# Layer 1's conditioning rows by four column tiles, and the first-key one-hot for eight tokens by two tensor operations

### What does this kernel compute?

```python
def ada_params(c, w, b, n):
    m = jax.nn.silu(c) @ w + b                      # 1 x 1024 by 1024 x (n * 1024)
    return [t[:, None, :] for t in jnp.split(m, n, axis=-1)]
...
def peer(h, w_q, sub_keys, u, v):
    q = (ht @ w_q).reshape(t, PEER_HEADS, 2, PEER_HALF)
    sub_scores = jnp.einsum('thpd,hpkd->thpk', q, sub_keys)
    s_top, i_top = lax.top_k(sub_scores, PEER_TOPK)  # 16 of 128 first keys, 16 of 128 second keys
    ...                                              # best 16 of the 256 pairs of each of 8 heads
    gates = jax.nn.softmax(best_s, axis=-1)
    ub = jnp.take(u, ib, axis=0)                     # 128 experts a token, of 16384
    vb = jnp.take(v, ib, axis=0)
    act = jax.nn.gelu(jnp.einsum('td,ted->te', xb, ub))
    return jnp.einsum('te,ted->td', gb * act, vb)
```

### What was edited?

The conditioning products of layer 1 take 32 columns of the repeated `silu(c)` as the stationary operand in place of 128. The eight blocks of the contraction are dealt to four column tiles of the array, each of which sums two of them into its own 32 partitions of the bank. ScalarE copies all 128 partitions, four row sums go through DRAM, and VectorE adds them in `ada_finish`. In the gate windows, the first-key one-hot of eight tokens is one comparison of 128x512 and one multiplication of 128x512, with the gathered row's work between them; it was eight operations of 128x64 ahead of that work. ScalarE's two Relu of 128x512 are one of 128x1024.

```diff
@@ PE: ada_second
-                    row_product(n % 2, wring[:, n % 2]).then_inc(w_used[n % 2], 1)
+                    for k in range(0, KB, CT):
+                        for j in range(CT):
+                            mm = pe.matmul(ps[n % 2][32 * j:32 * j + 32, 0:CW], sB[:, k + j, 0:32], wring[:, n % 2, k + j, :],
+                                           start=(k == 0), stop=(k == KB - CT), tile_position=(0, 32 * j),
+                                           skip_group_check=True)
+                    mm.then_inc(w_used[n % 2], 1)
@@ ACT: ada_second
-                    act.activation(ada_flat[:, n * CW:(n + 1) * CW], ps[n % 2][0:1, 0:CW], ACT.Copy).then_inc(ada_out[1], 1)
+                    act.activation(ada_part[:, n * CW:(n + 1) * CW], ps[n % 2][:, 0:CW], ACT.Copy).then_inc(ada_out[1], 1)
                 act.wait_ge(ada_out[1], N_ADA[1])
-                act.dma_start(ada_raw, ada_flat).then_inc(ld["ada_put"], 16)
-                act.wait_ge(ld["ada_put"], 16)
-                act.dma_start(ada_c[:], ada_raw.rearrange("o (p n) -> (o p) n", p=P)).then_inc(ld["ada_got"], 16)
+                for j in range(CT):
+                    act.dma_start(ada_raw[j:j + 1, :], ada_part[32 * j:32 * j + 1, :]).then_inc(ld["ada_put"], 16)
+                act.wait_ge(ld["ada_put"], 16 * CT)
+                act.dma_start(ada_c[:], ada_raw.rearrange("j (p n) -> p j n", p=P)).then_inc(ld["ada_got"], 16)
@@ ACT: second_hot
-                    for j in range(0, U_TOK, 4):
-                        ins = act.activation(oh2[:, u % 2, j:j + 4, :], oh2[:, u % 2, j:j + 4, :], ACT.Relu,
-                                             scale=-1.0, bias=one)
-                    ins.then_inc(oh2_ok, 1)
+                    act.activation(oh2[:, u % 2], oh2[:, u % 2], ACT.Relu, scale=-1.0, bias=one).then_inc(oh2_ok, 1)
@@ DVE: first_hot, window_gates
-                for j in range(U_TOK):
-                    c = u * U_TOK + j
-                    ins = dve.tensor_scalar(ohg[:, u % 2, j, :], iota_keys[:, w * W_KEYS:(w + 1) * W_KEYS],
-                                            sel_T[:, 0, c:c + 1], sel_T[:, 2, c:c + 1], ALU.is_equal, ALU.mult)
-                ins.then_inc(ohg_ok, 1)
+                keys_w = iota_keys[:, w * W_KEYS:(w + 1) * W_KEYS].unsqueeze(1).to_broadcast([P, U_TOK, W_KEYS])
+                me(dve.tensor_tensor(ohg[:, u % 2], keys_w, sel_cols(0, u), ALU.is_equal))
+
+            def first_hot_gates(u):
+
+                me.sync()
+                dve.tensor_tensor(ohg[:, u % 2], ohg[:, u % 2], sel_cols(2, u), ALU.mult).then_inc(ohg_ok, 1)
...
                     if u > 0:
                         beside(u - 1)
+                    if u < UNITS_G:
+                        first_hot_gates(u)
+                    if u > 0:
                         weigh_acts(L, w, u - 1)
@@ DVE: ada_finish
-                me(dve.tensor_tensor(ada_c[:], ada_c[:], fin_c[:, 0, :], ALU.add))
-                me.sync()
-                me(dve.tensor_tensor(ada_c[:], ada_c[:], fin_c[:, 1, :], ALU.add))
-                me.sync()
-                dve.tensor_tensor(ada_c[:], ada_c[:], fin_c[:, 2, :], ALU.mult).then_inc(ada_ok, 1)
+                me(dve.tensor_tensor(ada_c[:, 0:2, :], ada_c[:, 0:2, :], ada_c[:, 2:4, :], ALU.add))
+                me.sync()
+                me(dve.tensor_tensor(ada_c[:, 0, :], ada_c[:, 0, :], ada_c[:, 1, :], ALU.add))
+                me.sync()
+                for part in range(2):
+                    me(dve.tensor_tensor(ada_c[:, 0, :], ada_c[:, 0, :], fin_c[:, part, :], ALU.add))
+                    me.sync()
+                dve.tensor_tensor(ada_c[:, 0, :], ada_c[:, 0, :], fin_c[:, 2, :], ALU.mult).then_inc(ada_ok, 1)
```

More of the change, by code:

```diff
@@ L81 @@
 W_KEYS = NK // WINDOWS
+CT = 4
 DSLOTS = 3
@@ L154, in bass_trunk @@
         fin_c = sb("fin_c", [P, 3, 64])
-        ada_c = sb("ada_c", [P, 64])
+        ada_c = sb("ada_c", [P, CT, 64])
         amax = sb("amax", [P, 2, NT])
@@ L200, in bass_trunk @@
         act_s = bigf[:, 8 * D:24 * D].rearrange("p (i t) -> p i t", t=DT)
-        ada_flat = bigf[0:1, 8 * D:16 * D]
+        ada_part = bigf[:, 8 * D:16 * D]
         dring = [wring[:, 0].rearrange("p k n -> p (k n)"), wring[:, 1].rearrange("p k n -> p (k n)"),
@@ L887, in dense_experts @@
                     act.wait_ge(ada_ok, 1)
-                    act.dma_start(ada_rows.rearrange("o (p n) -> (o p) n", p=P), ada_c[:]).then_inc(ld["ada_fin"], 16)
+                    act.dma_start(ada_rows.rearrange("o (p n) -> (o p) n", p=P), ada_c[:, 0, :]).then_inc(ld["ada_fin"], 16)
                 selected(L)
@@ L1344, in end_dense, with sel_cols @@
                 dve.wait_ge(x_ffn[L], NT)
+            def sel_cols(row, u):
+                return sel_T[:, row, u * U_TOK:(u + 1) * U_TOK].unsqueeze(2).to_broadcast([P, U_TOK, W_KEYS])
             def first_hot(L, w, u):
@@ L1627 @@
     out = nc.dram_tensor("out_y", (S, D), F32, kind="ExternalOutput").ap()
-    ada_raw = nc.dram_tensor("ada_raw", (1, 8 * D), F32).ap()
+    ada_raw = nc.dram_tensor("ada_raw", (CT, 8 * D), F32).ap()
     ada_rows = nc.dram_tensor("ada_rows", (1, 8 * D), F32).ap()
```

### Where does the old version spend its time?

How to read it: one execution, slowest core, us unless ns; L and a number is a source line. 1 busy time by engine, 2 the same in 40 slices (tenths; PEclk the granted TensorE clock), 3 DMA queues, 4 the chain that set the end, 5 groups by cost and what they waited for, 6 DMA issues and landing times.

```text
span 3742.4 us, 36605 instructions
## 1 busy us (share of the span) xinstructions
PE 3328.5 (89%) x12604; PEld 2379.4 (64%) x12604; DVE 2293.8 (61%) x5084; ACT 780.7 (21%) x1979; POOL 1210.7 (32%) x1028
## 2 busy tenths in 40 slices
PE   7998887799899999999959988899779999969993
PEld 6447565688876666864446567578667666649441
DVE  0215579960986663786651325478698866679667
ACT  1101100000940000740022331110075000039000
POOL 0000123360246663136600000012631366652664
PEclk9999999999579999669969979999956999965997
DMA  8125368896479998479921105257963799984997
GB/s 323 62 80 201 123 237 320 293 382 223 141 269 411 411 411 321 137 252 409 411 93 68 45 25 209 93 186 250 413 218 126 292 411 411 412 331 141 378 410 306
DMA packets 222807, 957.81 MB, mean 256 GB/s; under 512 B 23473, under 2 KB 23729, under 8 KB 189105
## 3 DMA queue, kind: packets, MB, share of 16 engines
q0 software_dynamic: 147456, 536.94, 38.4%
q1 hardware_dynamic: 72224, 404.78, 28.5%
q10 hardware_dynamic: 2962, 13.99, 0.9%
HBM read 953.44 MB, written 2.16 MB: 255 GB/s over the span
## 4 chain that ended last, share of the span: by engine, by line
PE 45%; DMA 25%; DVE 13%; ACT 8%; POOL 5%; issue 4%; DVEq 0%; SPq 0%; ACTq 0%; POOLq 0%
DMA big<-in_v,idx 14%; PE psum L626 12%; PE psum L663 7%; PE psum L636 6%; PE psum L474 5%; DMA big<-in_u,idx 5%; POOL big L1553 5%; PE psum L440 4%; DMA wring<-in_wstream 4%; ACT rows L866 4%; PE psum L386 3%; PE psum L548 2%; ACT rows L870 2%; DVE hs L1312 2%; PE psum L521 1%
## 5 line engine op out<-in xcount | busy, mean ns | idle before, releaser
L1553 POOL DMA_INDIRECT big<-in_u,idx x512 | 608.1, 1188 | 1837.6 <-DVE dots L1302 955.4
L1312 DVE SCALAR_TENSOR_TENSOR hs<-big,dots,hs 128x1024 f32<-128x1024 f32 x512 | 654.1, 1285 | 300.3 <-DMA big<-in_v,idx 298.8
L1553 POOL DMA_INDIRECT big<-in_v,idx x512 | 602.4, 1177 | 660.7 <-DVE hs L1312 452.7
L1302 DVE CUSTOM_DVE_ANT_0 big<-big,hs 128x1024 f32<-128x1024 f32 x512 | 620.1, 1223 | 206.4 <-DMA big<-in_u,idx 198.3
L636 PE MATMUL psum<-wring,big 128*128 128x512 f32 x1376 | 605.7, 596 | 1.6 <-DVE big L1362 1.6
L626 PE MATMUL psum<-hT,wring 128*128 128x256 f32 x2720 | 599.4, 380 | 7.7 <-DMA wring<-in_d 7.7
L626 PEld LDWEIGHTS psum<-hT,wring 128*128 128x128 f32 x2720 | 518.0, 190 | 96.7 <-issue 28.1
L663 PE MATMUL psum<-rows 128*128 128x64 f32 x2048 | 466.4, 423 | 73.7 <-DVE rows L1353 39.7
L663 PEld LDWEIGHTS psum<-rows 128*128 128x128 f32 x2048 | 446.3, 330 | 94.7 <-issue 94.7
L636 PEld LDWEIGHTS psum<-wring,big 128*128 128x128 f32 x1376 | 263.0, 191 | 314.7 <-issue 310.6
L843 ACT ACTIVATE big<-psum 128x512 f32<-128x512 f32 x128 | 76.5, 597 | 1271.0 <-PE psum L626 1271.0
(11 more groups left out here) (175 smaller groups left out, 2337.4 us busy)
## 6 DMA issues: line engine op xcount, KB each, us to landing
wring<-in_wstream SPq DMA_DIRECT2D x116, 1024.0 KB, 4.8
wring<-in_v SPq DMA_DIRECT2D x86, 1024.0 KB, 9.3
wring<-in_d SPq DMA_DIRECT2D x85, 1024.0 KB, 7.9
rows<-in_d SPq DMA_DIRECT2D x43, 1024.0 KB, 8.0
rows<-in_v SPq DMA_DIRECT2D x42, 1024.0 KB, 9.3
big<-in_wfirst SPq DMA_DIRECT2D x8, 1024.0 KB, 22.2
big<-in_u,idx POOLq DMA_INDIRECT x512, 10.7
big<-in_v,idx POOLq DMA_INDIRECT x512, 14.0
```

The lines of the kernel that those rows point to most:

```text
L1302: dve.tensor_tensor_reduce(buf, buf, hs[:, t, :], 1.0, 0.0, ALU.mult, ALU.add, dots[:, t, s:s + 1]).then_inc(g_used, 1)
L1312: dve.scalar_tensor_tensor(total, ring[:, q % RING, :], dots[:, t, s:s + 1], total, ALU.mult, ALU.add).then_inc(g_used, 1)
L1553: pool.indirect_dma_start(ring[:, q % RING, :], None, table, bass.IndirectOffsetOnAxis(ap=idx[:, t, s:s + 1], axis=0)).then_inc(g_got[q % ...
```

### How fast was the old version?

| what | value |
|---|---|
| time, median of 3 runs | 3743.41 us (3735.66 to 3747.96) |
| profiled execution: its own time, its span | 3744.3 us, 3742.4 us |
| busy: PE, DVE, ACT, POOL | 3328.5, 2293.8, 780.7, 1210.7 us |
| 500 to 704 us (layer 1's conditioning rows): PE, DVE, ACT busy | 145.11, 188.28, 12.48 us; clock 0.93, DMA share 0.84 |
| 704 to 935 us (first half of the dense activations, layer 0) | 223.08, 112.93, 20.40 us; clock 0.99, DMA share 0.78 |
| 944 to 1070 us (first window of gates, layer 0) | 116.64, 117.34, 119.54 us; clock 0.50, DMA share 0.47 |
| a unit's eight products (L663) on the chain of waits | 3.66 us, in all four windows |
| first L636 group after the first window, and the next | 10.09 us, 6.87 us |

### Faster or slower?

The kernel now needs 1.5% less time.

The changed kernel took 3689.23 us (median of 4 runs, 3684.38 to 3690.55) beside 3745.68 us for the kernel before (median of 4, 3735.66 to 3751.41). The ratio is 0.9845, with a 95% interval of 0.9821 to 0.9869: 49 to 67 us faster.

The account below looks back on a forecast made before the run. The prediction took conditioning to be bound by buffer landing plus TensorE's hold, with a similar DMA floor, and the windows by ScalarE and TensorE alternating. 38 - 3 + 12 = 47 us faster gave 3697 us, range 3677 to 3727.

Parts of the forecast that it names:

- the two places: Conditioning stage of layer 1 and the gate windows: 38 us less 3 us from the first, 12 us from the second.
- the hold before and after: Conditioning stage: TensorE holds a chunk 3.73 us before; overlapped column tiles cut it to near 1 us, perhaps 1.7 us.
- the floor of the DMA engines: Conditioning stage: the stream's 2.8 us a chunk over the 0.63 left by gathers gives 4.5 us a chunk, 144 us.
- the loss to the clock afterwards: Dense products behind the conditioning stage: they start at a low clock, which gives back 3 us.
- the round of landing and hold: Conditioning stage: 7.9 us landing plus 3.73 us on TensorE; two buffers give 11.8 us for two chunks, 190 us for 32.
- The gain of the stage: Conditioning stage: 150 us expected, a gain of 38 us after a little imperfect overlap.
- The gate windows: Gate windows: one Relu of about 1.15 us brings a unit from 3.82 to 3.73 us, 12 us over 128 units.
- VectorE's saving: Gate windows: VectorE's 1.87 us become about 1.3 us and leave slack; splitting them around the gathered row costs nothing.
- What follows the stage: After conditioning: VectorE waited 81.35 us for ScalarE's gates, so it doesn't hold the rest and the gain passes on.
- The other side: Conditioning stage: no tile overlap, exposed weight loads, about 5 us a chunk, ending near 3752 us; slower had 0.03.

### Why was the prediction right?

The main cause of the measured 56 us is the overlap of four column tiles on TensorE. TensorE held a chunk's buffer for 4.51 us on average from the chunk's landing to its last product, and holds it for 1.95 us now; the landings took 6.8 us before and after. This brought the chunks of layer 1's conditioning weights 4.54 us apart instead of 5.76 us. With the conditioning part alone the kernel took 3706.91 us beside 3741.47 us. With the same tiled products done four times over in the changed kernel, which lengthens only the hold, it took 3737.03 us beside 3741.20 us. With the narrow operand on one tile, which takes the overlap away, it took 3739.41 us beside 3741.47 us. The rest comes from ScalarE's single Relu of 128x1024 in the gate windows: alone it took the kernel to 3729.84 us beside 3741.47 us.

The direction, the two places and the size came out as forecast (3697 us, range 3677 to 3727 us). Three terms were off and partly cancelled: the hold before and after (4.51 and 1.95 us, not 3.73 and 1 to 1.7 us), the floor of the DMA engines (lower than 4.5 us a chunk), and the loss to the clock afterwards (under 1 us, not 3 us).

**The hold of a chunk's buffer.** The prediction named the round of landing and hold as what sets the stage, and that was right: 6.81 us of landing, 4.51 us of hold and 0.18 us up to the next issue make 11.5 us for two chunks before, and 6.85, 1.95 and 0.21 us make 9.0 us after. Its figures came from single rows. The landing of 7.9 us was one of the longer ones, and the hold of 3.73 us was that of full clock without a chunk waiting behind the other; so the stage before was put at 190 us where 32 times 5.76 us is 184 us. The new hold was put near 1 us, perhaps 1.7 us at half clock; the lower clock came, as it had expected, and the hold was 1.98 us in most rounds. At full clock a set took 1.07 us: the first sets of the run with the conditioning part alone, on TensorE's timeline, still have it.

```profile
521.36 1.07 PE L693 MATMUL psum<-wring,rows 128*32 128x256 f32 x16
```

Against 3.73 us for the eight products one after the other that is a factor of 3.5 from four tiles; the fall of the clock leaves 1.9 of it. The Trainium skill, "TensorEngine Tiling (Array Packing)", section "Key Properties", says that different tiles can load weights and multiply in parallel. The trace agrees: at full clock the eight products of 32 columns took 3.64 us on one tile and 1.07 us on four.

**The floor that the DMA engines set.** The prediction took 4.5 us a chunk from the stream's share of their time, and 4.54 us was measured. That agreement is luck: the floor lies lower. With half the products left out, the hold was 1.12 us and the chunk 4.34 us, with the DMA share at 0.95. The same working with the rows of the changed kernel (58.3% of 149 us for 33.61 MB, and 33.8% for the gathers where it had kept 36.8%) gives 4.1 us, an estimate. So at 4.54 us the round of landing and hold still set the pace.

**The gain of the stage.** The forecast of 38 us (its 190 less 150 is 40) meets the 37.9 us of this pair of traces (178.5 less 140.6 us from first copy to last), and that too is partly luck: the same stretch took 178.5, 183.4 and 170.8 us in three traces with the old products, and 140.6 and 145.5 us in two with the tiled ones, 34.5 us apart on average. In the measured pair another 5.4 us lie ahead of the first copy: 2.5 us because the first set is itself shorter (1.07 us, not 3.62 us), and 2.9 us because it began earlier, which is scatter.

**The restart of the clock.** The prediction gave back 3 us for dense products at a low clock, because after a gate window TensorE's first group takes 10.09 us and not 6.87 us. But the kernel before started them at a low clock too. The first 64 records (before, then after) take 15.88 and 16.50 us, where later ones take 13.98 us:

```profile
711.27 15.88 PE L626 MATMUL psum<-hT,wring 128*128 128x256 f32 x64 [7.68 <-DMA wring<-in_d]
```

```profile
667.95 16.50 PE L627 MATMUL psum<-hT,wring 128*128 128x256 f32 x64 [7.74 <-DMA wring<-in_d]
```

TensorE had idled 7.7 us before them in both kernels. So only 0.6 us of the loss was new; the 1024 records of the first dense activations took 223.72 us on the chain, and 223.09 us before.

**The gate windows.** The chain was read as ScalarE and TensorE in turn, with one double-size Relu at 1.15 us, giving 3.73 us a unit (3.82 us before) and 12 us over 128 units. The Relu took 1.15 us, the unit 3.73 us, and 0.092 us times 128 is 11.8 us; the lead grew by 11.7 us in the four windows. With the Relu alone the unit was 3.73 us; with VectorE's new one-hot alone it stayed at 3.82 us and the kernel at a ratio of 1.0000. VectorE's saving was off the path, as forecast.

**What follows the stage.** VectorE had waited 81.35 us for ScalarE's gates before the first window, and that wait was to absorb the earlier start. It did. In the changed kernel half of it is left:

```profile
894.16 0.55 DVE L1243 TENSOR_REDUCE gsum<-gates 128x24 f32<-128x384 f32 x1 [39.54 <-ACT gates L856]
```

Every later mark of the run with the conditioning part alone stands 32 to 34 us early.

**The other side.** Tiles that don't overlap and pay for exposed weight loads were to cost 5 us a chunk and end near 3752 us. One narrow tile took 3.64 us for the eight products and the kernel 3739.41 us beside 3741.47 us: no overlap would have meant no gain from the stage, and no loss.

**What stays open.** The forecast sum was 47 us, the medians lie 56 us apart, and the parts measured alone give 0.9909 times 0.9963, a ratio of 0.9872, about 48 us. The 8 us between are not an interaction in the windows, which gain 2.9 to 3.0 us each in the changed kernel, as with the Relu alone. In the traces they lie ahead of the dense experts: these start 43.3 us early in the changed kernel and 33.6 us early with the conditioning part alone, by the same code up to there (668.0 and 677.7 us). With the old products they start at 704.1 to 711.3 us in three traces, and at 695.1 us with the narrow operand on one tile, whose kernel was no faster. So the 8 us are within this scatter and the intervals; what makes the stage vary from one execution to the next isn't settled.

### What carries over to other kernels?

A buffer that TensorE must leave before its refill can start pays landing plus hold in every round. Shortening the products then pays in time even where the engine isn't busy most of the time. The DMA engines' share limits how far that goes, so work it out first; here it rose from 0.85 to 0.92, and halving the products once more still shortened the round. Take landing and hold as averages over the stage: a single row can miss a lower clock or a chunk that waits behind another. A product whose output needs only one row can be dealt by blocks of the contraction to four column tiles; count on less than the factor of four (here 3.5 at full clock, and 1.9 with the lower clock that the emptier engine was granted). In a ring of engines that hand each other two buffers, find the pair that alternates, and don't expect anything from work saved on the third engine while it still waits for the other two.

### What did the hardware show that was not expected?

The GpSimd operation that issues a gather took 0.936 us on average between 955 and 1040 us with VectorE's old one-hot, and 1.144 us in the same stretch with the new one alone. Another trace with the new one-hot has 1.138 us there, and three more with the old one have 0.936, 0.936 and 0.971 us. The two rows are groups by line (count, busy us, mean ns of one, idle before and its releaser), before and with the new one-hot alone:

```profile
L1553 POOL DMA_INDIRECT big<-in_v,idx x23 | 21.5, 936 | 68.1 <-DVE hs L1312 68.1
```

```profile
L1562 POOL DMA_INDIRECT big<-in_v,idx x22 | 25.2, 1144 | 58.9 <-DVE hs L1312 58.9
```

The gather is released when VectorE's sum (L1312) ends, and what VectorE does next is now an operation with both tensor operands in SBUF instead of one that reads PSUM. The Trainium skill, "Advanced Engine Details and Errata", section "GPSIMD Details", says that GpSimd shares a read and a write interface with VectorE and conflicts with its instructions that have two SBUF inputs. The rows agree with it in direction, by 0.2 us a gather, but no run took that cause apart from others, so it is not shown. It cost nothing, since GpSimd idled in the windows.

The clock also surprised in one more way: TensorE's clock fell from 0.93 to 0.56 in the conditioning stage as its busy share fell from 72% to 43%, yet the dense products that followed, after 7.74 us of idling, ran at 0.99 from 667.9 to 892 us, 16.50 us for the first 64 records included. In the gate windows the clock was 0.50 with the engine busy for 93% of the time, and the first group behind one took 9.0 to 10.1 us before the change and 8.6 to 10.0 us after it (three windows each), against 6.87 us for the groups that follow.
